# Softmax reciprocals stored as rows, once per head pair, and an output norm that works in place

**Trace summary.** How to read it: one execution, slowest core, us unless ns; L and a number is a source line. 1 busy time by engine, 2 the same in 40 slices (tenths; PEclk the granted TensorE clock), 3 DMA queues, 4 the chain that set the end, 5 groups by cost and what they waited for, 6 DMA issues and landing times. The chain is left out here.

```text
span 1381.0 us, 22035 instructions
## 1 busy us (share of the span) xinstructions
PE 1200.6 (87%) x7370; PEld 1076.1 (78%) x7370; DVE 925.0 (67%) x1535; ACT 685.1 (50%) x1183; POOL 372.5 (27%) x437
## 2 busy tenths in 40 slices
PE   3999997799998999957999971999999999999950
PEld 2999986677787887845888851999999999999940
DVE  7655533578877787746456686677777777777746
ACT  4222222466665666643222222666676666666634
POOL 2322210234423000001222114243323433334217
PEclk9999998899999999988999995999999999999985
DMA  7244455954634211019554471789888899888747
GB/s 270 77 162 153 157 192 193 318 52 84 83 67 74 11 30 31 13 26 300 180 156 137 141 248 52 256 266 272 283 267 255 271 267 289 264 253 281 192 122 270
DMA packets 173743, 242.18 MB, mean 175 GB/s; under 512 B 25856, under 2 KB 135936, under 8 KB 173696
## 3 DMA queue, kind: packets, MB, share of 16 engines
q1 hardware_dynamic: 163840, 206.97, 47.9%
q0 software_dynamic: 9856, 34.61, 11.6%
HBM read 179.37 MB, written 62.18 MB: 175 GB/s over the span
## 5 line engine op out<-in xcount | busy, mean ns | idle before, releaser
L2097 PE MATMUL ps_gate_up<-xT_hi_lo,w_hi 128*128 128x384 f32 x896 | 263.0, 357 | 1.4 <-DVE xT_hi_lo L2022 1.4
L2098 PE MATMUL ps_gate_up<-xT_hi_lo,w_lo 128*128 128x192 f32 x896 | 225.3, 251 | 0.0
L2017 DVE TENSOR_TENSOR w_lo<-w_raw,w_hi 128x2048 fp32r<-128x2048 f32 x93 | 212.2, 2282 | 0.0
L1957 ACT ACTIVATE w_hi<-w_raw 128x2048 fp32r<-128x2048 f32 x92 | 175.7, 1910 | 0.0
L2098 PEld LDWEIGHTS ps_gate_up<-xT_hi_lo,w_lo 128*128 128x128 f32 x896 | 171.7, 192 | 0.6
L2097 PEld LDWEIGHTS ps_gate_up<-xT_hi_lo,w_hi 128*128 128x128 f32 x896 | 169.7, 189 | 2.4 <-issue 1.7
L822 ACT ACTIVATE pT_hi<-ps_probsT 128x512 fp32r<-128x512 f32 x160 | 87.0, 596 | 77.6 <-PE ps_probsT L1035 77.1
L916 DVE TENSOR_REDUCE neg_max<-ps_scores 128x1 f32<-128x1024 f32 (+1 forms) x80 | 97.5, 1219 | 33.6 <-PE ps_scores L76 33.6
L1873 POOL TENSOR_TENSOR d_wait_carrier<-d_zero 128x1 f32<-128x1 f32 x78 | 33.5, 429 | 291.1 <-PE ps_xT L2086 151.9
L929 DVE TENSOR_TENSOR pT_lo<-ps_probsT,pT_hi 128x512 fp32r<-128x512 f32 x160 | 101.5, 675 | 4.4 <-ACT pT_hi L822 4.4
L831 ACT ACTIVATE probs<-ps_scores,neg_max 128x1024 f32<-128x1024 f32 (+1 forms) x96 | 93.4, 978 | 20.1 <-DVE neg_max L916 20.1
(11 more groups left out here) (256 smaller groups left out, 3111.8 us busy)
## 6 DMA issues: line engine op xcount, KB each, us to landing
w_raw<-in_w_gate SPq DMA_DIRECT2D x32, 1024.0 KB, 5.0
w_raw<-in_w_up SPq DMA_DIRECT2D x32, 1024.0 KB, 10.6
w_raw<-in_w_down SPq DMA_DIRECT2D x32, 1024.0 KB, 7.0
scratch_x<-x SPq DMA_DIRECT2D x24, 512.0 KB, 2.7
scratch_v<-v_out SPq DMA_DIRECT2D x12, 512.0 KB, 4.6
v_hi_lo<-scratch_v SPq DMA_DIRECT2D x8, 768.0 KB, 9.6
x_again<-scratch_x SPq DMA_DIRECT2D x12, 512.0 KB, 3.7
scratch_acc<-acc_out SPq DMA_DIRECT2D x12, 512.0 KB, 3.1
```

What stands on the lines that cost most here:

```text
L1957: act.activation(w_hi[c][:, :], raw[:, c, :], ACT.Copy).then_inc(hi_done, 1)
L2017: nc.vector.tensor_tensor(w_lo[c][:, :], raw[:, c, :], f32(w_hi[c][:, :]), ALU.subtract).then_inc(lo_done, 1)
L2097: nc.tensor.matmul(ps[:, 0:2 * N], w_hi[chunk][:, at], xT[:, k, :], start=k == 0, stop=False)
L2098: nc.tensor.matmul(ps[:, 0:N], w_lo[chunk][:, at], xT[:, k, 0:N], start=False, stop=False)
```

**Starting point.**

| | us |
|---|---|
| median of 3 runs | 1376.04 (1371.38 to 1380.82) |
| the profiled execution | 1383.11 |
| its span in the profile | 1381.0 |
| TensorE matmul busy | 1200.6 (87%) |
| VectorE busy | 925.0 (67%) |
| ScalarE busy | 685.1 (50%) |
| GpSimd busy | 372.5 (27%) |
| granted TensorE clock, mean | 0.949 |

**Computes.**

```python
def _layer_norm(x, g, b):
    mu = jnp.mean(x, axis=-1, keepdims=True)
    var = jnp.mean(jnp.square(x - mu), axis=-1, keepdims=True)
    return (x - mu) * lax.rsqrt(var + LN_EPS) * g + b

def _encoder_layer(x, ...):                 # 1536 tokens: 1024 sample, 512 prompt; D_MODEL 1024
    proj = x @ w_in                         # [u | q_lat | kv_lat | k_rope]
    pool_out = _pool_mixer(...)
    attn_out = _mla(...)                    # 8 heads: p = softmax(scores); o = p @ v, v_dim 64
    mix = concat([pool_out, attn_out]) @ w_o
    x = _layer_norm(DEEPNORM_ALPHA * x + mix, ln1_g, ln1_b)
    x = _layer_norm(DEEPNORM_ALPHA * x + _expert_choice_ffn(x, ...), ln2_g, ln2_b)
    return x
```

**Patch.** Attention no longer stores the reciprocals block by block. Once per head pair TensorE transposes all 24 columns of them into 24 rows of 128 in the PSUM bank ps_q, ScalarE copies these to SBUF, and one DMA stores them. The mix stage's queue waits for the last of these stores before it loads `inv`; the later waits for single blocks go. In the output norm each of the twelve tiles has its own place in w_raw and is worked on in place; all loads are issued before the first store. ScalarE takes the statistics of five tiles where it had four, and VectorE the last step of four tiles where it had three.

```diff
@@ attention, sync
+                    if b == BLOCKS - 1:
+                        sp.wait_ge(inv_copied, i + 1)
+                        heads = bass.ds(2 * i if last else sp.snap(2 * i), 2)
+                        sp.dma_start(dram["inv"][heads, :].rearrange("h (t p) -> (h t) p", p=P), inv_row[:, :]).then_inc(inv_stored, 16)
                     sp.wait_ge(o_added, UNITS * i + 2 * b + 2)
                     sp.dma_start(dram["mixT"][rows, blk * BLK:(blk + 1) * BLK], o_out[:, b % 2, :]).then_inc(
                         o_late_stored[b - 4] if b >= 4 else o_stored[b % 2], 16)
-                    sp.wait_ge(inv_done, STEPS * i + last_step[2 * b + 1] + 1)
-                    of_head = dram["inv"][bass.ds(2 * i + head if last else sp.snap(2 * i + head), 1), :]
-                    tiles = slice(4 * blk, 4 * blk + 4)
-                    with nc.allow_non_contiguous_dma("a float per row, once a block"):
-                        sp.dma_start(of_head.rearrange("h (t p) -> p (h t)", p=P)[:, tiles], inv_sum[:, head, tiles]).then_inc(inv_stored[head][blk], 16)
...
             for s in range(2):
                 sp.wait_ge(o_stored[s], 32 * PAIRS)
-                sp.wait_ge(inv_stored[s][0], 16 * PAIRS)
@@ attention, scalar
+            def copy_inverses(i):
+                act.wait_ge(inv_turned, i + 1)
+                act.wait_ge(inv_stored, 16 * i)
+                act.activation(inv_row[:, :], ps_q[inv_as_rows], ACT.Copy).then_inc(inv_copied, 1)
...
+                copy_inverses(i)
                 copy_low(i, UNITS - 1)
@@ attention, vector
-                b = steps[n][0]
-                if n == first_step[b]:
-                    dve.wait_ge(inv_stored[b // 3][b % 3], 16 * i)
+                if n == 0:
+                    dve.wait_ge(inv_turned, i)
@@ attention, tensor
+                if b == 1:
+                    pe.wait_ge(inv_copied, i)
...
                 outputs(i, UNITS - 2)
+                pe.wait_ge(inv_done, STEPS * i + STEPS)
+                pe.wait_ge(q_rotated, BLOCKS * i + (BLOCKS if last else BLOCKS + 1))
+                pe.wait_ge(o_added, UNITS * i + UNITS - 2)
+                nc.tensor.transpose(ps_q[inv_as_rows], inv_sum[:, :, :].rearrange("p h t -> p (h t)"), ident[:, :]).then_inc(inv_turned, 1)
@@ mix, sync
                 sp.dma_start(mix_raw[:, slot, :, :], by_slice("mixT")[:, 4:8, cols]).then_inc(mix_loaded[slot], 16)
+                if isinstance(s, int) and s == 0:
+                    sp.wait_ge(late.inv_stored, 16 * N_HEADS // 2)
...
                         sp.wait_ge(late.o_late_stored[1], 16 * N_HEADS // 2)
-                        for h in range(2):
-                            sp.wait_ge(late.inv_stored[h][2], 16 * N_HEADS // 2)
@@ output norm
-    SLOTS = 6
-    SUMS_ON_SCALAR = (2, 5, 7, 10)
-    ENDS_ON_VECTOR = (3, 8, 11)
+    SUMS_ON_SCALAR = (2, 4, 6, 8, 10)
+    ENDS_ON_VECTOR = (3, 6, 9, 11)
...
     def load(self, sp, t):
-        if t >= self.SLOTS:
-            sp.wait_ge(self.z_done, t - self.SLOTS + 1)
-        sp.dma_start(self.a[t % self.SLOTS], self.dram["acc"][t * P:(t + 1) * P, :]).then_inc(self.loaded[t % self.SLOTS], 16)
+        sp.dma_start(self.rows[t], self.dram["acc"][t * P:(t + 1) * P, :]).then_inc(self.loaded[t], 16)
...
+        self.sums(act, 2)
         for t in range(N_TILES):
-            if t == 0:
-                self.sums(act, 2)
-            elif t + 3 in self.SUMS_ON_SCALAR:
+            if t not in self.ENDS_ON_VECTOR:
+                y = self.rows[t]
+                act.wait_ge(self.rstd_done, t // 2 + 1)
+                act.wait_ge(self.z_done, t + 1)
+                act.activation(y, y, ACT.Copy, scale=self.rstd[:, t:t + 1]).then_inc(self.scaled, 1)
+            if t and t + 3 in self.SUMS_ON_SCALAR:
                 self.sums(act, t + 3)
...
         def product(t):
-            if t >= self.SLOTS:
-                dve.wait_ge(self.stored[t % self.SLOTS], 16 * (t // self.SLOTS))
             self.wait_stats(dve, t)
-            nc.vector.scalar_tensor_tensor(out=self.y[t % self.SLOTS], in0=self.a[t % self.SLOTS], scalar=self.moments[:, t, 0:1],
+            nc.vector.scalar_tensor_tensor(out=self.rows[t], in0=self.rows[t], scalar=self.moments[:, t, 0:1],
                                            in1=self.g_wide[:, :], op0=ALU.subtract, op1=ALU.mult).then_inc(self.z_done, 1)
@@ experts, sync
-            for t in range(norm.SLOTS):
-                norm.load(sp, t)
-            for t in range(norm.SLOTS, N_TILES):
+            for t in range(N_TILES):
                 if t == SAMPLE_TILES:
                     sp.wait_ge(scattered[1], 16 * N_EXPERTS)
                 norm.load(sp, t)
-                norm.store(sp, t - norm.SLOTS)
-            for t in range(N_TILES - norm.SLOTS, N_TILES):
+            for t in range(N_TILES):
                 norm.store(sp, t)
```

More of the change, by code:

```diff
@@ L648, in phase_attention @@
         neg_max = m.sb("neg_max", [P, 2, 2])
-        row_sum, inv_sum = m.sb("row_sum", [P, 4]), late.inv_sum
+        row_sum, inv_sum, inv_row = m.sb("row_sum", [P, 4]), m.sb("inv_sum", [P, 2, N_TILES]), late.inv_row
+        inv_as_rows = (slice(0, 2 * N_TILES), slice(0, P))
         wq_raw, wq_wide = handed.wq_raw, m.sb("wq_wide", [P, QT_, 2, P])
@@ L680, in phase_attention @@
             m.sem("b_" + x) for x in ("o_done", "inv_done", "o_low_copied", "o_added"))
+        inv_turned, inv_copied = m.sem("b_inv_turned"), m.sem("b_inv_copied")
         o_stored = [m.sem(f"b_o_stored{s}") for s in range(2)]
@@ L1087, in __init__ @@
     def __init__(self, m):
-        self.uT, self.inv_sum = m.sb("uT_then_o_out", [P, 4, 2 * P]), m.sb("inv_sum", [P, 2, N_TILES])
+        self.uT, self.inv_row = m.sb("uT_then_o_out", [P, 4, 2 * P]), m.sb("inv_row", [2 * N_TILES, P])
         self.o_out = self.uT[0:V_DIM, :, :].rearrange("p (b g) t -> p b (g t)", b=2)
@@ L1091, in __init__ @@
         self.o_late_stored = [m.sem(f"o_late_stored{x}") for x in range(2)]
-        self.inv_stored = [[m.sem(f"inv_stored{h}_{x}") for x in range(3)] for h in range(2)]
+        self.inv_stored = m.sem("inv_stored")
         self.done_with = []
@@ L1276, in step @@
                         sp.wait_ge(late.o_late_stored[0], 16 * N_HEADS // 2)
-                        for h in range(2):
-                            sp.wait_ge(late.inv_stored[h][1], 16 * N_HEADS // 2)
                 if not isinstance(s, int) or 0 < s < N_TILES - 1:
@@ L1647, in __init__ @@
         rows = experts.raw[:, :, :].rearrange("p c (h d) -> p (c h) d", d=D)
-        self.a, self.y = [rows[:, b, :] for b in range(self.SLOTS)], [rows[:, self.SLOTS + b, :] for b in range(self.SLOTS)]
+        self.rows = [rows[:, t, :] for t in range(N_TILES)]
         self.ln_g, self.ln_b = m.sb("ln2_g_all", [P, D]), m.sb("ln2_b_all", [P, D])
@@ L1653, in __init__ @@
         self.half_neg, self.eps, self.carrier = m.sb("e_minus_half", [P, 2]), m.sb("e_eps", [P, 2]), m.sb("e_wait_carrier", [P, 1])
-        self.loaded, self.loaded_by_experts = experts.loaded, 16 * N_EXPERTS
-        self.stored = [m.sem(f"e_stored{b}") for b in range(self.SLOTS)]
+        again = experts.N_CHUNKS
+        self.loaded = experts.loaded + [m.sem(f"e_loaded{t}") for t in range(again, N_TILES)]
+        self.loaded_by_experts = [16 * N_EXPERTS if t < again else 0 for t in range(N_TILES)]
+        self.stored = m.sem("e_stored")
         (self.consts_loaded, self.filled, self.widened, self.stats_part, self.stats_by_vector, self.stats_by_scalar, self.eps_added,
@@ L1661, in wait_loaded @@
     def wait_loaded(self, eng, t):
-        eng.wait_ge(self.loaded[t % self.SLOTS], self.loaded_by_experts + 16 * (t // self.SLOTS) + 16)
+        eng.wait_ge(self.loaded[t], self.loaded_by_experts[t] + 16)
     def wait_stats(self, eng, t):
@@ L1688, in store @@
         name, first = ("y_sample", 0) if t < SAMPLE_TILES else ("y_prompt", SAMPLE_TILES)
-        sp.dma_start(self.dram[name][(t - first) * P:(t - first + 1) * P, :], self.y[t % self.SLOTS]).then_inc(self.stored[t % self.SLOTS], 16)
+        sp.dma_start(self.dram[name][(t - first) * P:(t - first + 1) * P, :], self.rows[t]).then_inc(self.stored, 16)
     def fill(self, pool):
@@ L1708, in add_bias @@
             pool.wait_ge(self.scaled, len([x for x in range(t + 1) if x not in self.ENDS_ON_VECTOR]))
-            y = self.y[t % self.SLOTS]
+            y = self.rows[t]
             pool.tensor_tensor(y, y, self.ln_b[:, :], ALU.add).then_inc(self.y_by_pool, 1)
@@ L1727, in sums @@
     def sums(self, act, t):
-        a, done = self.a[t % self.SLOTS], 3 * self.SUMS_ON_SCALAR.index(t)
+        a, done = self.rows[t], 3 * self.SUMS_ON_SCALAR.index(t)
         self.wait_loaded(act, t)
@@ L1739, in sums_and_scale @@
     def sums_and_scale(self, act):
+        self.sums(act, 2)
         for t in range(N_TILES):
-            if t == 0:
-                self.sums(act, 2)
-            elif t + 3 in self.SUMS_ON_SCALAR:
-                self.sums(act, t + 3)
```

(15 more changed lines are left out.)

**Predicted.** The prediction took two seams where TensorE has nothing to run as the places of gain: 8.5 + 4.0 - 0.8 = 11.7 us off 1376.04 (0.85%). It predicted 1364.5 us, range 1358 to 1370.

**Effect.** The edit hardly moved the run time (-0.48%).

The kernel after takes 1371.87 us (median of 19 runs, 1369.58 to 1376.40); the kernel before took 1378.21 us beside it (median of 19, 1371.33 to 1386.06). The ratio is 0.9952, 95% interval 0.9939 to 0.9965: 6.6 us less (0.48% of 1378.21). That is within one per cent, where the chances had their weight, but 1371.87 lies above the forecast range of 1358 to 1370.

A forecast was written before the change was run, and what follows sets the result against it.

The forecast's parts named there:

- the chances: Whole kernel: 0.38 for faster by over 1%, 0.58 for within 1%, 0.04 for slower.
- two seams: Handover from attention to mix stage, 8.5 us, and output norm, 4.0 us; TensorE has nothing to run there.
- The seam between attention and mix is a jam of single floats: Mix stage's start: loads stand behind hundreds of four-byte elements; inv_rows should land near 614.3 instead of 622.80, saving 8.5 us.
- It is passed on in full, since w_o moves up too: Mix stage: all 8.5 us come off the path, since w_o's load moves up with inv_rows.
- The queue's new wait for the reciprocals' store: Loading queue at the mix stage: the wait should end before it is reached; no cost counted.
- The output norm gives 4.0 us: Output norm: VectorE's waits of 1.30, 1.12 and 2.11 us, 4.5 in sum, should vanish; counted as 4.0.
- The stores I feared would bunch: Output norm's end: stores start later, and the last may bunch or wait for GpSimd, so 4.0 us counted, not 4.5.
- The pair ends cost 0.2 us each, 0.8 us in all: Four head pair ends in attention: TensorE's turn and its copy cost about 0.2 us each, 0.8 in all.
- The change acts at these two seams and nowhere else: Whole kernel: the change acts at attention to mix (8.5 us) and the output norm (4.0 us).
- The rival I named: Bunched stores eat norm's gain and 2 us more, mix queue waits, pair ends cost 1 us each: about 1380 us; slower 0.04.

**Why the prediction was wrong: a third place that it did not look at.**

**The measured outcome and its main cause.** The kernel became 6.6 us faster, ratio 0.9952 (0.9939 to 0.9965), where 11.7 was forecast. The gain was forecast at two seams, where TensorE has nothing to run: the handover from attention to the mix stage, and the output norm. Their sum came out as forecast; what failed was the assumption that taking away the single-float stores acts only there. These stores had also held back GpSimd's loads for the pool mixer's window sums: for the third window GpSimd waited 7.6 to 14.4 us in four traces with the stores and 4.0 to 4.3 in three without them. With them gone the sums of the fourth window started at 316.60 us instead of 341.18 (330.4 to 331.6 in other executions) and ran into VectorE's rounding of the second pair's weights: wk_lo took 2.56 us instead of 0.42 and wq_lo 3.09 instead of 0.95, TensorE stood for 6.22 us and came back at a granted clock of 0.53 over the next five microseconds. The stretch took 24.24 us instead of 17.56. With nothing but a wait that keeps those sums behind the weights, the changed kernel took 16.19 us there and came to 1362.95 us, 0.9877 of before (0.9848 to 0.9906).

The forecast of 1364.5 us was missed by 7.4. The missing gain is 5.1 of that; another 2.2 us are the kernel before, which took 1378.21 us here and 1376.04 in the three runs that the forecast started from.

**Step by step.**

- *The seam between attention and mix is a jam of single floats.* Right. With the last pair's single-float stores alone replaced by one copy of 12 KB (that pair's reciprocals left out), VectorE's idle time there fell from 14.21 to 7.56 us, and the kernel took 1374.72 us against 1380.68 (ratio 0.9958). I gave it 8.5 us; it measures 6.6. The term was too large because I had the reciprocals (inv_rows) land 4.3 us after the stage's start, a figure for which I had no row; from the issue of the first load (612.55) to the use of inv_rows (618.97) it took 6.4.
- *It is passed on in full, since w_o moves up too.* Right as far as the traces tell: TensorE's idle time fell by the same 6.6 us (18.78 to 12.20). The queue's new wait for the reciprocals' store cost nothing there: their load was issued at 613.03 us, right behind that of the outputs at 612.55.
- *The output norm gives 4.0 us.* Right in mechanism, too small: 6.0. The three waits (1.30, 1.12, 2.11 us) went, and the stretch from the first statistics to VectorE's end shrank from 34.1 to 29.1 us. The stores I feared would bunch did not: from VectorE's end to the end of the span it took 6.4 us before and 5.5 after. I had taken off 0.5 us from the waits' 4.5, where 0.5 came on top within VectorE's stretch and 0.9 behind it. With the norm's part of the change alone the kernel took 1372.61 us against 1380.45, ratio 0.9942.
- *The pair ends cost 0.2 us each, 0.8 us in all.* A guess with no row behind it, and harmless: from the second q_work of the third pair to that of the fourth, where neither trace has a collision, it took 87.67 us before and 87.85 after, 0.18 more.
- *The change acts at these two seams and nowhere else.* This is the step that failed. The two mis-sized seams cancel by luck (6.6 + 6.0 = 12.6 against 12.5 forecast), and the collision takes 6.7 of it in this pair of traces, leaving 5.9, beside the 6.6 measured. With attention's and the seam's part of the change alone the kernel took 1378.85 us against 1380.45, ratio 0.9987 (0.9968 to 1.0007): the seam's gain is real, and attention hands most or all of it back. From the first q_work of attention to the last it took 340.4, 335.4 and 341.9 us in three traces of before's attention without a wait, 343.2 and 342.9 in the two with the reciprocals stored as rows, and 336.2 with the rows and the wait. So what the collision costs against the kernel before depends on the execution; what the wait saves is 7 us by these traces.

The rival I named, bunched stores and dear pair ends, played no part.

**What the page before could have shown.** Its trace holds the same kind of collision in small: at 415.6 us wk_lo took 1.48 us beside GpSimd's third prompt window, and the granted clock was 0.77 between 415 and 420 us, as this window of it shows (columns as in TensorE's windows above).

```profile
415.00:420.00 5.00, 2.25 (x13) 2.02 (x12) 5.00 (x8) 1.69 (x3) 2.36 (x4) 0.77 0.22 71
```

At 316.07 us VectorE's copy of the next weights (wq_wide) took 3.04 us beside the sample's third window, 0.76 after the change. GpSimd's waits of 12 and 14 us for its loads were there too, on an engine that no one waited for. The question to ask was what starts earlier when they end.

**How the engines got in each other's way.** The rows show VectorE's subtractions of two SBUF operands lasting until GpSimd's instruction beside them is over, while its subtractions that read PSUM keep their time (each of the 160 that make pT_lo took 0.66 to 0.69 us, in every trace). The Trainium skill, page "SBUF — State Buffer", section "Who interferes with whom", says that a VectorE instruction with two SBUF inputs contends with a GpSimd instruction that reads SBUF, and calls the port pair that the two share an exclusive lock. The trace agrees: wk_lo (0.42 us alone) took 2.56 us and ended 0.3 us behind GpSimd's end. The Trainium skill's page "DMA: Bandwidth & Descriptors", section "Issuing engines are not separate DMA queues", says that DMAs of all issuing engines run on the same 16 DMA engines. The trace agrees: with the single-float stores of SyncE's queue gone, GpSimd's wait for its third window's loads fell from 7.6 to 14.4 us to 4.0 to 4.3.

**What stays open.** The two traces differ by 11.3 us where the medians differ by 6.3. Before's trace holds a second collision worth 3.2 us (19.44 us for a stretch that took 16.17 and 19.72 with the same attention code in two other executions), which explains part of that. About 2 us are left, 1.6 of them between the mix's first matmul and the norm, a stretch that took from 712.4 to 715.8 us in the seven traces; they were not traced to a cause. Whether such collisions cost the kernel before anything on average stays open: with a wait against that one it took 1377.60 us against 1380.45, ratio 0.9985 (0.9967 to 1.0003). Nor was it tried to take away the lower clock without the standstill, so how the 6.7 us divide between the two isn't shown.

**What to carry to other kernels.**

Taking transfers away can also speed up loads of another engine, here GpSimd's: list the loads of engines off the critical path, see which instructions they release, and ask what will run beside them when they start 14 to 25 us earlier, as here. Where GpSimd works on SBUF tiles next to a VectorE that is on the path, pin GpSimd's start with a semaphore behind the VectorE work with two SBUF operands; here one wait gave 10.4 us by the ratios (7 to 8 by the traces), where the whole change had given 6.6. At a stage's start, look at the last transfers of the stage before: here six stores of 2 KB each, written float by float, cost the next stage's first loads 6.6 us.

**What the hardware showed that was not expected.**

- Six stores of 512 single floats (2 KB each) in the last head pair were worth 6.6 us of idle time at the seam (14.21 to 7.56 us), and in that time an issue of a DMA held SyncE's queue for 6.01 us instead of 0.43.
- A VectorE instruction of 0.42 us became 2.56 us beside GpSimd, one of 0.95 us became 3.09. Behind the resulting standstill of 6.22 us TensorE's granted clock was at 0.53 over 330 to 335 us and 0.79 over 335 to 340, so a matmul of 512 columns took 0.63 us where it took 0.40 before the standstill.
- The same collision reached a copy: VectorE's copy of wq_wide at the end of the first head pair took 0.75 or 0.76 us in the three traces with reciprocals stored as rows, and 1.00, 2.95, 3.04 and 4.47 us in the four without, where GpSimd's third window was still running beside it.
- The long instructions repeat: 2.56 and 3.09 us in both traces that hold the rows without the wait.
